# Half of three weighted expert sums moved from VectorE to TensorE in a two-layer decoder kernel

### What is the reference?

```python
def one_block(xb):                       # 128 tokens
    q = (xb @ w_q).reshape(BLOCK, PEER_HEADS, 2, PEER_HALF)
    s = jnp.einsum('thcd,hcnd->thcn', q, sub_keys)
    top_s, top_i = lax.top_k(s, PEER_TOPK)
    ...
    best_s, best_j = lax.top_k(cand_s..., PEER_TOPK)     # 8 heads x 16 experts
    g = jax.nn.softmax(best_s, axis=-1)
    ue = u[eidx]
    ve = v[eidx]                         # 128 rows of 2048 for each token
    act = jax.nn.gelu(jnp.einsum('thkd,td->thk', ue, xb), approximate=False)
    return jnp.einsum('thk,thkd->td', g * act, ve)
```

### Which lines change?

In phases 1, 3 and 5, from slot 4, 60 and 60 on, VectorE adds only columns 0 to 1023 of the row. TensorE adds columns 1024 to 2047: ScalarE makes a 128x128 diagonal matrix of the slot's weights (the identity scaled by one weight per partition), and two matmuls of 512 columns with it accumulate over the slots in two PSUM banks. Eight diagonals are kept in free parts of two tiles. At the end of the phase VectorE waits for the last matmul and adds the PSUM part to X once. A gather now waits for both users of its buffer. ScalarE's squares wait for that last addition (`merged`), and in phase 5 its copies of X into PSUM come after it.

```diff
+SHARED = {1: 4, 3: 60, 5: 60}
+DVE_COLS = 1024
+DIAGS = 8
+def shared_before(phase, n=0):
+    return sum(SLOTS - j for p, j in SHARED.items() if p < phase) + (max(n - SHARED[phase], 0) if phase in SHARED else 0)
...
+        part = bank(4, 2)
+        diag = [t[:, at + i * P:at + (i + 1) * P] for t, at in ((KT, 512), (A, 1408)) for i in range(DIAGS // 2)]
+        def landings(phase, n):
+            return 16 * ((phase * SLOTS + n) // RING + 1)
...
                     pool.wait_ge(ring_free, phase * SLOTS + n + 1)
+                    at = phase * SLOTS + n - RING
+                    if at >= 0 and shared_before(at // SLOTS, at % SLOTS + 1):
+                        pool.wait_ge(pe_freed, shared_before(at // SLOTS, at % SLOTS + 1))
...
+            def diagonals(phase, n0, n1):
+                act.wait_ge(wgt_ready, (phase + 1) // 2)
+                for n in range(n0, n1):
+                    k = shared_before(phase, n)
+                    if k >= DIAGS:
+                        act.wait_ge(pe_freed, k - DIAGS + 1)
+                    nc.scalar.activation(diag[k % DIAGS], ident[:, :], ACT.Identity,
+                                         scale=wgt[:, n:n + 1]).then_inc(diag_ready, 1)
...
                     gelus(0, 0)
+                    diagonals(1, SHARED[1], 88)
                 gate_exp(0, b)
+                if b:
+                    diagonals(1, 88, SLOTS)
...
-                act.wait_ge(ring_free, RING + 2 * SLOTS * (b + 1))
+                act.wait_ge(merged, b + 1)
                 squares(3 + 2 * b)
...
                 copy_queries("wq1", b)
+                diagonals(3 + 2 * b, SHARED[3 + 2 * b], 112)
                 gate_exp(1, b)
+                diagonals(3 + 2 * b, 112, SLOTS)
             act.wait_ge(routed, 4)
             for c in range(4):
                 nc.scalar.copy(bank(c), H[:, 1, c * CH:(c + 1) * CH]).then_inc(lifted, 1)
+            act.wait_ge(merged, 3)
+            squares(7)
             for c in range(4):
                 nc.scalar.copy(bank(4 + c), X[:, 1, c * CH:(c + 1) * CH]).then_inc(lifted, 1)
-            act.wait_ge(ring_free, RING + 6 * SLOTS)
-            squares(7)
             gelus(1, 1)
...
+            def weigh_part(phase):
+                n0 = SHARED[phase]
+                for n in range(n0, SLOTS):
+                    k = shared_before(phase, n)
+                    pe.wait_ge(diag_ready, k + 1)
+                    pe.wait_ge(landed[n % RING], landings(phase, n))
+                    for c in range(2):
+                        at = DVE_COLS + c * CH
+                        last = nc.tensor.matmul(bank(4 + c), diag[k % DIAGS], ring[:, n % RING, at:at + CH],
+                                                start=(n == n0), stop=(n == SLOTS - 1))
+                    last.then_inc(pe_freed, 1)
-            def key_scores(keys, count):
+            def key_scores(keys, count, phase):
...
                 last.then_inc(rs_done, 1)
+                weigh_part(phase)
                 pe.wait_ge(routed, count)
...
-                acc = last_x if phase == 7 else X[:, b, :]
-                V.scalar_tensor_tensor(out=acc, in0=ring[:, s % RING, :], scalar=weight, in1=acc,
+                cols = DVE_COLS if i * PEER_K + s >= SHARED.get(phase, SLOTS) else D
+                acc = last_x if phase == 7 else X[:, b, 0:cols]
+                V.scalar_tensor_tensor(out=acc, in0=ring[:, s % RING, 0:cols], scalar=weight, in1=acc,
                                        op0=ALU.mult, op1=ALU.add).then_inc(ring_free, 1)
...
-                link(V.tensor_tensor(wgt[:, :], gelu[:, :], gate[:, b, :], ALU.mult))
+                V.tensor_tensor(wgt[:, :], gelu[:, :], gate[:, b, :], ALU.mult).then_inc(wgt_ready, 1)
+                dve.wait_ge(wgt_ready, o + 1)
...
                 dve.wait_ge(ring_free, (phase + 1) * SLOTS + RING)
+                if phase in SHARED:
+                    dve.wait_ge(pe_freed, shared_before(phase, SLOTS))
+                    cols = X[:, b, DVE_COLS:D]
+                    V.tensor_tensor(cols, part, cols, ALU.add).then_inc(merged, 1)
+                    dve.wait_ge(merged, (phase + 1) // 2)
...
             norm(7)
-            dve.wait_ge(lifted, 8)
+            dve.wait_ge(lifted, 4)
             expert_dots(1, 1, 6)
+            dve.wait_ge(lifted, 8)
             expert_sum(1, 7)
```

More of the change, by code:

```diff
@@ L250, in program @@
         lifted = sem("lifted")
+        wgt_ready, diag_ready, pe_freed, merged = sem("wgt_ready"), sem("diag_ready"), sem("pe_freed"), sem("merged")
         vec_step, act_step, pool_step = sem("vec_step"), sem("act_step"), sem("pool_step")
@@ L792, in _ @@
             pe.wait_ge(chunk_copied, copied_before("wq0", 1) + 4)
-            key_scores(PKT0, 2)
+            key_scores(PKT0, 2, 1)
             for b in range(NB):
@@ L840, in _ @@
                 pe.wait_ge(chunk_copied, done + 4)
-                key_scores(PKT1, 3 + b)
+                key_scores(PKT1, 3 + b, 3 + 2 * b)
         @block.vector
@@ L1246, in _ @@
             norm(7)
+            dve.wait_ge(lifted, 4)
+            expert_dots(1, 1, 6)
             dve.wait_ge(lifted, 8)
-            expert_dots(1, 1, 6)
             expert_sum(1, 7)
```

### Where does the old version spend its time?

How to read it: one execution, slowest core, us unless ns; L and a number is a source line. 1 busy time by engine, 2 the same in 40 slices (tenths; PEclk the granted TensorE clock), 3 DMA queues, 4 the chain that set the end, 5 groups by cost and what they waited for, 6 DMA issues and landing times.

```text
span 3588.8 us, 15961 instructions
## 1 busy us (share of the span) xinstructions
PE 1185.5 (33%) x4612; PEld 812.5 (23%) x4612; DVE 2756.6 (77%) x2783; ACT 174.4 (5%) x361; POOL 1871.9 (52%) x1042
## 2 busy tenths in 40 slices
PE   7999744544000053145550034135553000000000
PEld 3786631344000021121550011132253000000000
DVE  0030498775999877996749986998585999999998
ACT  1111000000000000000000000010000010000000
POOL 0020257475777864774646685577383663333332
PEclk9999967776555566567775566557676555555555
DMA  6336699997998999999978899899997889999998
GB/s 234 114 125 211 243 413 412 414 414 314 364 372 345 418 415 414 380 408 413 403 307 324 322 415 414 336 373 410 394 414 284 334 332 422 422 422 422 422 422 340
DMA packets 255045, 1288.02 MB, mean 359 GB/s; under 512 B 22785, under 2 KB 26881, under 8 KB 122497
## 3 DMA queue, kind: packets, MB, share of 16 engines
q0 software_dynamic: 147728, 1074.86, 73.7%
q1 hardware_dynamic: 107248, 212.37, 16.1%
HBM read 1285.05 MB, written 2.10 MB: 359 GB/s over the span
## 4 chain that ended last, share of the span: by engine, by line
DMA 34%; DVE 33%; PE 17%; issue 12%; POOL 2%; ACT 1%; DVEq 0%; SPq 0%; PEldq 0%; ACTq 0%
DVE X L1049 15%; DVE ps L1049 8%; PE ps L625 8%; DMA HT<-in_peer_wq 6%; DMA HT<-in_w_out 4%; PE ps L641 4%; PE ps L621 4%; DMA ring<-in_peer_u,eidx 4%; DMA MT<-in_w_out 3%; DMA PR<-in_w_out 3%; DMA PR<-in_peer_wq 3%; DMA A<-in_peer_wq 3%; DMA PR<-in_w_uq 2%; DMA MT<-in_w_uq 2%; POOL ring L431 2%
## 5 line engine op out<-in xcount | busy, mean ns | idle before, releaser
L431 POOL DMA_INDIRECT ring<-in_peer_v,eidx x512 | 938.0, 1832 | 724.7 <-DVE X L1049 408.2
L431 POOL DMA_INDIRECT ring<-in_peer_u,eidx x512 | 902.0, 1762 | 671.1 <-DVE dots L1041 476.6
L1041 DVE CUSTOM_DVE_ANT_0 kdup<-ring,H 128x2048 bf16<-128x2048 f32 x384 | 880.1, 2292 | 132.2 <-DMA ring<-in_peer_u,eidx 124.7
L1049 DVE SCALAR_TENSOR_TENSOR X<-ring,wgt,X 128x2048 f32<-128x2048 f32 x384 | 903.0, 2352 | 81.9 <-DMA ring<-in_peer_v,eidx 71.2
L1049 DVE SCALAR_TENSOR_TENSOR ps<-ring,wgt,ps 128x2048 f32<-128x2048 f32 x128 | 301.5, 2355 | 20.3 <-DVE ps L1049 6.0
L1041 DVE CUSTOM_DVE_ANT_0 kdup<-ring,ps 128x2048 bf16<-128x2048 f32 x128 | 292.7, 2287 | 12.8 <-DVE dots L1070 4.3
L604 PE MATMUL ps<-ident,H 128*128 128x128 f32 x144 | 29.0, 387 | 654.7 <-DVE H L876 653.6
L625 PE MATMUL ps<-PR,MT 128*128 128x512 f32 x240 | 166.6, 861 | 166.5 <-DMA PR<-in_w_out 95.3
L621 PE MATMUL ps<-HT,PR 128*128 128x128 f32 x1024 | 160.7, 333 | 98.7 <-DMA PR<-in_peer_wq 96.1
L621 PEld LDWEIGHTS ps<-HT,PR 128*128 128x128 f32 x1024 | 156.5, 246 | 103.2 <-DMA PR<-in_peer_wq 95.0
L604 PEld LDWEIGHTS ps<-ident,H 128*128 128x128 f32 x144 | 26.4, 207 | 657.2 <-issue 657.2
(11 more groups left out here) (185 smaller groups left out, 1344.2 us busy)
## 6 DMA issues: line engine op xcount, KB each, us to landing
ring<-in_w_in SPq DMA_DIRECT2D x18, 2048.0 KB, 9.1
PR<-in_peer_wq SPq DMA_DIRECT2D x32, 1024.0 KB, 33.6
PR<-in_w_out SPq DMA_DIRECT2D x24, 1024.0 KB, 41.0
ring<-in_w_out SPq DMA_DIRECT2D x8, 2048.0 KB, 8.0
A<-in_peer_wq SPq DMA_DIRECT2D x16, 1024.0 KB, 39.2
A<-in_w_out SPq DMA_DIRECT2D x12, 1024.0 KB, 40.9
HT<-in_peer_wq SPq DMA_DIRECT2D x8, 1024.0 KB, 40.5
ring<-in_peer_u,eidx POOLq DMA_INDIRECT x512, 15.1
```

The source lines that it names most:

```text
L431: pool.indirect_dma_start(ring[:, n % RING, :], None, table, bass.IndirectOffsetOnAxis(eidx[:, b, n:n + 1], 0)).then_inc(landed[n % RING], 16)
L1041: V.tensor_tensor_reduce(out=junk, in0=ring[:, s % RING, :], in1=last_h if phase == 6 else H[:, b, :], scale=1.0, scalar=0.0, op0=ALU.mult ...
L1049: V.scalar_tensor_tensor(out=acc, in0=ring[:, s % RING, :], scalar=weight, in1=acc, op0=ALU.mult, op1=ALU.add).then_inc(ring_free, 1)
```

### How long did it take before?

| | |
|---|---|
| runs | 3591.7 us (3591.56 to 3592.82) |
| profiled execution | 3590.6 us, of which span 3588.8 us |
| VectorE busy | 2756.6 us (77%) |
| TensorE matmuls busy | 1185.5 us (33%) |
| ScalarE busy | 174.4 us (5%) |
| GpSimd busy | 1871.9 us (52%) |
| DMA | 1288 MB, mean 359 GB/s |
| phases (first slot to first slot of the next) | 1: 873 to 1238; 3: about 1615 to 2076; 5: to 2940; 6: 2946.5 to 3256; 7: to 3578 |

### Did it help?

Run time went down by 3.8%.

The changed kernel takes 3456.6 us, the median of 4 runs (3453.5 to 3459.0), against 3591.7 for the kernel before, measured beside it in 4 runs too (3591.6 to 3592.8). The ratio is 0.962, with a 95% interval from 0.961 to 0.964. The profiled execution took 3459.0 us, with a span of 3457.2. The forecast was 3461, its range 3436 to 3515.

What follows compares the result with a forecast made beforehand. VectorE bounds the stretches of phases 1, 3 and 5, and the change passes the bound to DMA's gathers. Gains of 43.3 + 39.4 + 47.7 = 130.4 us off 3591.7 give 3461.3; range 3436 to 3515.

Steps and rivals of the forecast that it cites:

- The bound and the floor: Stretches of phases 1, 3 and 5: the bound passes from VectorE to DMA, at 2.484 us a gather.
- TensorE's slot: Weighted sums: TensorE's two matmuls take 2.1 us a slot, bounds 1.8 and 3.6, hidden below 2.484.
- The clock: Weighted sums: TensorE, busy some 80% in gaps of half a microsecond, is granted the full 2.4 GHz level.
- rival A: Weighted sums: TensorE stays at half clock, 3.35 to 3.6 us a slot, 3717 us in all; chance 0.04.
- Phase 1: 43.3 forecast: Phase 1 up to phase 2's first dot: ends at 1194.8 instead of 1238.06, gain 43.3 us.
- Phase 3: 39.4 forecast: Phase 3's stall up to slot 10 of phase 4: 34.4 us from the stretch, 5 from the stall.
- The stall: VectorE's wait for key scores in phases 3 and 5: four gathers not issued before it save 5 of 10 us.
- Phase 5: 47.7 forecast: Phases 5 and 6, to the last dot: gain 42.7 us, plus 5 for the stall.
- Rival D: Stalls and starts: each stall shrinks by 10 instead of 5, starts cost less, 15 us more gain, 3446 us; chance 0.10.
- B: Weighted sums: TensorE oscillates or restarts cost so much that a slot takes 2.7 us, 3534 us in all; chance 0.08.
- C: Gathers of the three stretches: 2.6 us each instead of 2.484, 28 us less gain, 3489 us; chance 0.13.
- the signs that were to show me wrong: Sum at 3.4 us a slot, GpSimd waiting for TensorE's counter with landings below 10 us, or stalls longer than 41 us.

Runs made afterwards that it cites:

- all three cuts: The changed kernel, where VectorE keeps 1024 columns, 3456.6 us, and two kernels differing from it only there: 1536 columns, 3481.5 us; 512 columns, 3477.9 us.
- one product a slot: The changed kernel with VectorE keeping 1536 columns instead of 1024, so TensorE adds only 512: 3481.5 us, ratio 0.970.
- the doubled kernel: The changed kernel with each of TensorE's products made a second time, into two further PSUM banks that nothing reads: 3673.8 us, ratio 1.024.

### Why the prediction held, and where its terms were off

**The bound and the floor: right.** The floor of 2.484 us, read from phase 6 alone, came out in all three stretches, and in the middle of phase 1 under all three cuts (420 to 422 GB/s). VectorE lost 274 us (286 forecast: the half-width add takes 1.284, not 1.25, and three merges came in), the diagonals 0.40 us each (0.31 taken, 0.6 the bound), the merge with its wait 2.1 us. TensorE's slot is 1.96 us, 2.1 taken. From the last half-width add (1198.06) to phase 2's first dot (1201.42) 3.4 us passed, 3.5 forecast.

**The clock: right but for three slots, and by less than it seems.** In the middle of phase 1 it was granted at 1.00, the 2.4 GHz level, with TensorE busy 155 of 200 us in gaps of 0.53, and so it stayed in all three stretches but for the 7 us at the end of phase 3. There it went to the 1.2 GHz level in the slot after a wait of 2.09 us beside the weights, though phase 1 kept 1.00 through waits as long (the window from 1127). It cost nothing: landings are 3.25 us apart there, and TensorE waited for one again, 0.75 us, before the slot at 1984.61. With one product a slot, TensorE busy 72 of 100 us in gaps of 0.42 or more, the clock was granted at 0.64 on average, and slots changed between 1.10 and 2.05 us. Why two products held it and one didn't isn't shown.

The prediction had no row that could settle this. It read its nearest one as 43 us of waiting before a slow burst. But 42.89 us is how long a load took; TensorE itself had waited 2.95 us:

```profile
540.92 6.69 PE L625 MATMUL ps<-HT,MT 128*128 128x512 f32 x8 [2.95 <-DMA HT<-in_w_out]
```

So the slow burst followed a wait of 3 us, not of 43, and rival A was nearer than I had it. The Trainium skill (TensorE: Matmul & The Clock Gate, HAM oscillation) warns of bursts that alternate with waits for DMA. The waits of its example are far longer than 0.5 us, a condition that the prediction left out when it put the whole change at the half-clock price by it; the run with one product shows a clock that goes up and down with short waits, the changed kernel, with waits as short, doesn't.

That one product at the 1.2 GHz level takes 2.05 us and hides under the floor is why it cost nothing. Two at that level would not: a slot that ran wholly at that level, in the kernel that shares from slot 58, took 3.75 us (granted clock 0.50), a little more than the doubled kernel's 3.4, which stands in for rival A.

**Phase 1: 43.3 forecast, 36.8 measured with it alone.** The term that was too small is the time between the first landing and the last. Slot 8's product starts at 884.41 (883 forecast; VectorE's first add itself began 1.4 us later, and between 871.5 and 876.4 in other executions). TensorE's row of slot 15 is at 903.47, 1.7 us later than seven gathers at 2.484 would put it. Two gaps of 1.5 and 0.5 us follow by 1030, and the stretch with the five 1 MB transfers beside it holds up the gathers by 14.4 us instead of 12.7. 1.4 + 1.7 + 2.0 + 1.7 = 6.8, and the phase ended 6.6 later than forecast. The first of the gaps comes after a routing piece of VectorE:

```profile
955.66 1.95 PE L778 MATMUL ps<-ring,KT 128*128 128x512 f32 x4 [0.54 <-ACT A L537]
959.62 1.96 PE L778 MATMUL ps<-ring,KT 128*128 128x512 f32 x4 [2.01 <-DMA ring<-in_peer_v,eidx]
```

DMA stayed at 420 GB/s through it, so the bytes were not lost but belong to gathers behind it; I haven't followed where they come back.

**Phase 3: 39.4 forecast, 51.1 measured.** The stretch itself was right: slot 10's dot of phase 4 came at 2024.28, 198.1 us after the stall's end, against 231.9 before: 33.8, where 34.4 was forecast. Two things were not. The stall was to give 5 of the 10 us of its four moved gathers, because "TensorE has its own work to do in between". It gave 9: the wait shrank by 5.5, and VectorE got there 3.6 us sooner. The runs with other starting slots show it again: what is moved across the stall comes back nearly one for one. And the 4 us that phase 4 was to give back for its empty ring are given back up to slot 10 (39.1 - 33.8 = 5.3) and won again before phase 5's stall: with phase 3 alone, that section is 657.4 us against 659.3.

**Phase 5: 47.7 forecast, 46.2 measured,** by two errors of opposite sign: the stall gave 9 instead of 5, and from the stall's end to the end of the last dot 481.7 us passed instead of the 476.8 forecast, so that the stretch gave 37.8 instead of 42.7.

**The sum was better than its parts.** Phase 1 was 6.5 too high, phase 3 was 11.7 too low, phase 5 1.5 too high. They cancel to 4 us. Rival D (3446) had the stalls right, 10 us each, and the starts wrong. That the total fell within 5 us of the forecast speaks for the floor, not for the terms around it.

**The rivals.** A: refuted by the clock rows, and priced by the doubled kernel. B: three slow slots of the 260 in the profiled execution (2.56 us, and 5.75 for two), and no stretch with slots near 2.7. C: refuted; GpSimd's instruction for a gather of the value rows fell from 1.83 to 1.45 us on average and the pitch is 2.484. Of the signs that were to show me wrong, slow slots came only at that one place, and no stall was over 41. GpSimd does wait for TensorE's counter, 162 us before the gathers of value rows; landings take 17 us at the median in the middle of phase 1, so the queue is full and the sign, which wanted less than 10, didn't come there. For a moment it came after each stall, where the ring stands still until TensorE frees slot 60 and the quickest landing takes 5.5 us. Phase 7 kept its length (332.3 us from its first add to the end in both).

### What carries over to other kernels?

Moving work off a busy engine is worth its distance to the next floor, not the work moved: here 1.07 us came off every add, and 0.3 to 0.6 us of a slot's time. Find the floor in a stretch where nothing but it is at work, and price each stage as items times floor plus what else that resource has to move. Where that resource is full nearly always, count only the time in which it has nothing to do: moving its transfers across a stall changes two sections by up to 19 us and their sum by no more than 4.

### Unexpected in the hardware

- Two products of 512 columns a slot were granted a clock of 1.00 in phase 1, with TensorE busy 78% of the time; one product a slot was granted 0.61 to 0.64, with TensorE busy 72%. What makes the difference isn't shown.
- TensorE's restart after a wait is small. One product takes 1.02 us inside the doubled kernel's stream, in which one begins every 0.858, and 1.10 after a wait: 0.08 us a slot, by ends that the profile models.
- One core moved 422 GB/s for hundreds of us, with gathers of 8 KB rows. The Trainium skill (DMA: Bandwidth & Descriptors, Bandwidth) holds both readings: the 358 GB/s that the prediction weighed, and a measured 425 GB/s for 16 MB on a core that streams alone, with 358 as its share when its neighbour streams too. This kernel runs on one core, so the second was the one that bore on it, and the trace agrees; the prediction quoted the first alone.
- With weights on another queue beside it a gather takes 3.25 us instead of 2.484, whatever the width of the add that waits for it.
